# Attention score products issued two groups ahead of the probability transposes in a hybrid encoder trunk

### What does this kernel compute?

```python
q = rms_norm(q, q_gain); k = rms_norm(k, k_gain)
scores = einsum("bcqkgd,bcskd->bckgqs", q, k_band) * (HEAD_DIM ** -0.5)   # own chunk of 64 and the one before
scores = where(valid, scores - slopes * dist, NEG_INF)
m = maximum(max(scores, -1), sink)
p = exp(scores - m)
denom = sum(p, -1) + exp(sink - m)
o = einsum("bckgqs,bcskd->bcqkgd", p / denom, v_band)
```

### Which lines change?

In TensorE's program, each round issues the new tile's groups 2 and 3 ahead of transposes 0 and 1, and the next tile's groups 0 and 1 ahead of transposes 2 and 3. The first round issues group 1 of tile 1 after the transposes of the values' inputs. TensorE's list has the same instructions as before in another order; the other engines' lists are as they were, and so is every wait.

```diff
                 score_products(t, 0, 0, 3)
                 score_products(t, 1, 1, 0)
                 v_transposes(t)
+                score_products(t, 1, 1, 1)
                 return
             for g in range(4):
-                if new is not None and g < 3:
-                    score_products(t, new, s, g + 1)
-                if g == 3 and new is not None and not (isinstance(new, int) and new == NT - 1):
-                    score_products(t, new + 1, 1 - s, 0)
-                if old is not None:
-                    probs_transposes(t, old, 1 - s, g)
-            if old is not None:
-                value_products(t, old, 1 - s)
+                if new is not None and g < 2:
+                    score_products(t, new, s, g + 2)
+                if new is not None and g in (2, 3) and new < NT - 1:
+                    score_products(t, new + 1, 1 - s, g - 2)
+                probs_transposes(t, old, 1 - s, g)
+            value_products(t, old, 1 - s)
```

### Where does the old version spend its time?

One profiled execution on the slowest core, in us unless ns is written; L12 is line 12 of the kernel. 1 busy time (PEld: TensorE's weight loads), 2 busy tenths in 40 slices (PEclk: granted clock), 3 DMA queues, 4 the chain that ended last, 5 costly groups with the idle time before them and its releaser, 6 DMA issues.

```text
span 2373.3 us, 41851 instructions
## 1 busy us (share of the span) xinstructions
PE 2302.9 (97%) x16639; PEld 1898.6 (80%) x16639; DVE 1422.8 (60%) x1961; ACT 803.0 (34%) x1283; POOL 407.9 (17%) x408
## 2 busy tenths in 40 slices
PE   7999999999999999999999999889999999999999
PEld 6888877877788888888888788657888888888887
DVE  4444567776446557656765832773475576557655
ACT  5111224444224323322332522683333223323323
POOL 0000021111232111110211300342321112111110
PEclk9999989999999999999999999999999999999999
DMA  3132100002211111111112121001111211111112
GB/s 128 62 129 80 44 11 3 3 3 84 71 36 54 54 53 53 44 53 55 51 44 62 44 57 35 1 1 44 40 56 48 62 52 45 53 53 45 52 53 89
DMA packets 167187, 119.34 MB, mean 50 GB/s; under 512 B 3662, under 2 KB 164260, under 8 KB 166564
## 3 DMA queue, kind: packets, MB, share of 16 engines
q1 hardware_dynamic: 164284, 100.65, 14.2%
q0 software_dynamic: 2736, 17.04, 1.9%
q10 hardware_dynamic: 56, 0.01, 0.0%
HBM read 106.68 MB, written 10.49 MB: 49 GB/s over the span
## 4 chain that ended last, share of the span: by engine, by line
PE 93%; DVE 3%; ACT 3%; issue 1%; DMA 0%; SPq 0%; ACTq 0%; DVEq 0%
PE ps L281 35%; PE ps L405 25%; PE ps L398 15%; PE ps L1190 2%; PE ps L1212 1%; ACT probs L2075 1%; PE ps L2349 1%; PE ps L297 1%; PE ps L352 1%; PE ps L1249 1%; PE ps L1727 1%; PE ps L1388 1%; PE ps L1221 1%; PE ps L1103 0%; PE ps L1944 0%
## 5 line engine op out<-in xcount | busy, mean ns | idle before, releaser
L236 ACT CAST w_hi<-w_raw 128x1024 fp32r<-128x1024 f32 x180 | 189.3, 1052 | 816.2 <-PE ps L281 596.9
L765 DVE TENSOR_TENSOR residual<-residual,ps 128x512 f32<-128x512 f32 x448 | 299.3, 685 | 159.8 <-PE ps L405 156.0
L281 PE MATMUL ps<-h_hi,w_hi 128*128 128x512 f32 x1232 | 384.0, 393 | 4.9 <-DVE h_lo L648 3.8
L281 PE MATMUL ps<-h_lo,w_hi 128*128 128x512 f32 x1232 | 380.7, 390 | 0.0
L281 PE MATMUL ps<-h_hi,w_lo 128*128 128x512 f32 x1232 | 380.3, 390 | 0.0
L281 PEld LDWEIGHTS ps<-h_hi,w_hi 128*128 128x128 f32 x1232 | 229.7, 189 | 52.8 <-issue 4.9
L281 PEld LDWEIGHTS ps<-h_lo,w_hi 128*128 128x128 f32 x1232 | 232.0, 188 | 48.9
L281 PEld LDWEIGHTS ps<-h_hi,w_lo 128*128 128x128 f32 x1232 | 231.9, 188 | 48.7
L240 DVE TENSOR_TENSOR w_lo<-w_raw,w_hi 128x1024 fp32r<-128x1024 f32 x180 | 225.2, 1251 | 27.1 <-ACT w_hi L236 27.1
L733 POOL TENSOR_TENSOR w_sums_raw<-w_raw 128x256 f32<-128x256 f32 x64 | 52.4, 818 | 1066.8 <-DMA w_raw<-in_mlp_down 647.1
L398 PE MATMUL ps<-h_hi,w_hi 128*128 128x512 f32 x512 | 199.2, 389 | 0.0
(11 more groups left out here) (398 smaller groups left out, 3972.3 us busy)
## 6 DMA issues: line engine op xcount, KB each, us to landing
w_raw<-in_mlp_up SPq DMA_DIRECT2D x64, 512.0 KB, 4.0
w_raw<-in_mlp_down SPq DMA_DIRECT2D x64, 512.0 KB, 3.4
w_raw<-in_w_in_ab SPq DMA_DIRECT2D x26, 512.0 KB, 3.8
w_raw<-in_w_qkv SPq DMA_DIRECT2D x10, 512.0 KB, 3.9
x_in_tile<-in_x POOLq DMA_DIRECT2D x8, 512.0 KB, 7.7
x_spill<-residual POOLq DMA_DIRECT2D x1, 4096.0 KB, 12.6
w_raw<-in_w_out_ab SPq DMA_DIRECT2D x8, 512.0 KB, 4.0
w_raw<-in_w_o SPq DMA_DIRECT2D x8, 512.0 KB, 3.9
```

The source lines that it names most:

```text
L236: nc.scalar.copy(WH[:, slot], WR[:, slot]).then_inc(w_hi, 1)
L281: m = nc.tensor.matmul(acc(a_slot, half), ww, xx[:, k, half * HALF:(half + 1) * HALF], start=first, stop=last)
L765: dn_dve.done(TT(xk, xk, PS[:, bank_n, :], ALU.add), step)
```

### What were the times without the change?

| what | value |
|---|---|
| median of three runs | 2374.42 us |
| profiled execution | 2375.09 us, span 2373.3 us |
| TensorE matmul busy | 2302.9 us (97%) |
| VectorE busy | 1422.8 us (60%) |
| ScalarE busy | 803.0 us (34%) |
| GpSimd busy | 407.9 us (17%) |
| mean granted TensorE clock | 0.992 |
| score products, first and last start | 1486.3 and 1593.4 us |

### What happened to the run time?

The kernel needs nearly the same time, 0.45% less.

The changed kernel takes 2366.24 us in the median of 14 runs (2356.45 to 2377.72), the kernel before 2373.74 us in the median of 14 (2368.1 to 2384.16). The ratio is 0.9955 with a 95% interval of 0.994 to 0.997, that is 10.7 us (7 to 14) less. Forecast was 2366 us. The difference of the medians, 7.5 us, lies at the lower edge of that interval; the ratio pairs runs of one chip.

What follows compares the result with a forecast made beforehand. No engine was full; a ring of waits between TensorE, VectorE and ScalarE closed each 13.4 us attention round. Six rounds saving 1.4 to 1.7 us give about 9 us: 2374.4 - 9 is about 2365.5; predicted 2366 us, 2362 to 2373.

Steps and rivals of the forecast that it cites:

- the ring: Attention rounds: group 1 scores queue behind old values; VectorE waits 1.43 us for them, ScalarE then 1.75 us for maxima.
- 9 us or 0.4% less: Whole kernel: six rounds, those of new tiles 2 to 7, save about 9 us, reaching the end nearly whole.
- the first and the last round stay as they are: Attention: these two rounds, bound by VectorE's start and by the final copies, were to save nothing.
- A new round of 11.7 to 12.0 us: Attention: estimated length of each of six rounds after the change, 1.4 to 1.7 us less.
- The 13.4 us: Attention before the change: length of a round, from five rounds between group 1 score products at 1522.24 and 1589.08 us.
- VectorE's wait of 0.43 us ahead of group 0: Attention round: VectorE's idle time before group 0, most of which was to be saved.
- up to 1.86 us: Attention: most that VectorE's round was to fall, with group 1 and group 0 scores found done.
- ScalarE's 11.3 us plus a few tenths for the values: New attention round: ScalarE's own work, plus its remaining wait for the values and the first transposes behind them.
- The way to the other side: Attention: transposes, copies and values late every round, idle time returns, about 2377 us; chance 0.03 for slower.
- The margin of 0.34 us: Attention: VectorE's read of group 3 ended at 1542.29 us, this far ahead of the products standing there, from 1542.63 us.

### Why was the prediction right?

**The cause.** TensorE takes its instructions in order, and the next tile's group 1 scores stood behind the old tile's values, which wait for ScalarE's last copies. So in every round TensorE waited for ScalarE, VectorE for TensorE's group 1 and ScalarE for VectorE's maxima: a ring of waits. In the six middle rounds, those of new tiles 2 to 7, VectorE had waited 12.1 us for scores (9.9 us of it for group 1) and ScalarE 9.9 us for maxima; after the change these waits are 0.4 and 0.5 us in all, and the rounds take 70.91 us instead of 79.71. The runs show that group 1's place opens the ring. With group 1 alone moved the rounds took 71.42 us, and with every group moved but this one 78.01 us, with no measurable gain in the time (ratio 0.999, interval 0.9977 to 1.0004).

**The time.** Forecast were 2366 us, 9 us or 0.4% less, nearly all of it from six rounds. Measured were 2366.24 us and a ratio of 0.9955 (0.994 to 0.997), which is 10.7 us less; that the median meets the forecast to 0.3 us is luck, with runs that scatter from 2356 to 2378 us. The rounds gave 8.8 us in the first pair of traces and 9.6 us in a second look at the kernel before. From the first score products to the end two traces of before took 887.0 and 887.5 us, three of the changed kernel 877.0, 877.1 and 877.0 us. That the first and the last round stay as they are held: in the first pair of traces the part ahead of the six rounds took 34.9 us and the last round 8.0 us both times. The 1.2 us that are missing from 10.0 lie behind the six rounds: from there to the end of the span it is 772.4 and 771.2 us, and ten traces run from 770.9 to 772.4 us.

**The size of a round.** A new round of 11.7 to 12.0 us was forecast, 1.4 to 1.7 us less than 13.4; the mean is 11.82 us, 1.47 us less. The 13.4 us were a mean over rounds of two kinds, though, which the forecast didn't see. Undisturbed rounds of before took 12.88 to 13.09 us, and these fell by 1.1 to 1.4 us only. The others had, or followed, a stretch in which TensorE's granted clock stood at its lower level of 1.2 GHz. Here is one, seen in stretches of the kernel before:

```profile
1554.50:1555.00 0.50, 0.00 (x0) 0.00 (x0) 0.50 (x3) 0.50 (x2) 0.00 (x0) 0.83 0.00 0
1555.00:1556.00 1.00, 0.96 (x5) 0.99 (x6) 0.97 (x3) 1.00 (x5) 0.00 (x0) 0.50 0.00 0
...
1557.00:1558.00 1.00, 1.00 (x6) 1.00 (x8) 0.00 (x0) 1.00 (x6) 0.00 (x0) 0.50 0.00 0
```

It begins at 1554.8 us, within the last 0.3 us of TensorE's longest idle time of the round. The longest one of all, in the round behind it, is followed by no drop:

```profile
1555.04 1.09 PE L1965 MATMUL ps<-constants,probs 128*128 128x128 f32 x4 [2.16 <-ACT probs_t_b L2088]
...
1569.55 0.63 PE L1965 MATMUL ps<-constants,probs 128*128 128x128 f32 x4 [2.56 <-ACT probs_t_b L2088]
```

The first trace of before has one such round of six (14.12 us, and the one behind it took 13.80 us), the second has three (13.75 to 14.09 us). The three traces of the changed kernel have none in 18 rounds. TensorE's longest wait ahead of those transposes fell from 2.6 to 1.2 us: they wait for a copy that ScalarE makes behind its second exponentials, and these no longer come late. That the shorter waits keep the drops away is likely, but not shown. So the gain has two parts, which the forecast didn't tell apart: about 7.1 us for the ring (78.01 us, the rounds with every group but 1 moved, where the ring is whole and no clock drop fell, less 70.91) and 1.7 to 2.5 us for the clock drops (79.71 and 80.52 less 78.01). Of the 9 us forecast for the ring, then, some 2 came by luck: its saving per round was put at 1.4 to 1.7 us and is about 1.2 us, and the drops, which the 13.4 us had in them, went as well. The Trainium skill, "TensorE: Matmul & The Clock Gate", Part 1, says that a clock gate sets the array to 1.2 or 2.4 GHz by how busy TensorE has been; the rows agree in so far as each of the five drops in 60 such rounds of ten traces stood at or behind an idle time, of 2.16 us above and of 1.72 to 2.06 us in the four others, where the clock fell 1.1 to 1.3 us after its end. Of the twelve idle times of 1.7 us or more in these rounds seven were followed by no drop, so when one comes isn't settled here.

**Two more steps that missed.** VectorE's wait of 0.43 us ahead of group 0, most of which was to go in every round, is still there in the round where it was read. The other waits for group 0 did go, but they were 0.17 and 0.27 us in two rounds, and 1.79 us in the one with the low clock. So VectorE's round didn't fall by up to 1.86 us but by its wait for group 1 (1.43 us in the round that was read). And the new round was put on ScalarE's 11.3 us plus a few tenths for the values. That is the floor, 11.55 us: with VectorE's division cut to a twelfth of its columns all six rounds took 11.54 to 11.56 us. But three of the changed kernel's rounds take 11.86 to 12.27 us, because VectorE is now on the chain. Here is its part of one round, from the chain of waits of the changed kernel:

```profile
1537.17 1.15 DVE probs L2019 x4
1538.34 0.96 DVE softmax_stats L2024
...
1539.94 1.14 DVE probs L2019 x4
1541.11 0.96 DVE softmax_stats L2024
1542.09 0.80 DVE softmax_stats L2027
```

**The way to the other side.** The fear was that the fourth transposes would be held behind group 1, which needs VectorE's read of group 3. The margin of 0.34 us between that read and the products did vanish, but TensorE's wait there is at most 0.4 us and 1.1 us in all six rounds; moving group 1 alone to the same place, or behind the transposes, made no difference to the six rounds (71.42 and 71.39 us).

**What stays open.** With group 1 alone moved, the kernel timed 3.6 us under before on one chip (interval 0.2 to 6.7) and 6.4 us on another; the full change timed 10.7, 13 and 9 us under before. The traces give 8.7 and 6.7 us for the one (887.0 less 878.3 and 880.3) and 10 us for the other. The order is the same, but the exact share of the other groups' places stays open: 0.5 us by the six rounds at full clock (71.42 less 70.91), 1.3 us to the end in the same pair of traces, and more where a clock drop falls in. Ahead of the attention all these kernels have the same instructions, yet in ten traces the first score products start anywhere from 1483.6 to 1499.3 us, which is more than the whole effect and would by itself make intervals as wide as these.

### What carries over to other kernels?

When an engine idles on another and both are under 90% busy in the stretch, follow the ring to the one instruction that sits in an in-order queue behind work that waits for something else; by the traces at full clock, moving that one gave nearly all that reordering every group gave. Then ask what its neighbour's own work is, since the new round is set by the fullest engine plus what it still waits for, here two engines within 0.5 us of each other. And cut such a stretch round by round with the granted clock beside it before taking a mean, because a change that removes a gap may take a clock drop away as well, and a mean hides which of the two was worth what.

### What did the runs show of the hardware?

A VectorE instruction on 128x4 elements (the negated maxima) takes 0.16 us, but 0.69 and 0.79 us beside a GpSimd instruction. In the changed kernel, VectorE:

```profile
1539.33 0.69 DVE L2027 SCALAR_TENSOR_TENSOR softmax_stats<-softmax_stats,minus_sinks 128x4 f32<-128x4 f32 x1
...
1542.09 0.79 DVE L2027 SCALAR_TENSOR_TENSOR softmax_stats<-softmax_stats,minus_sinks 128x4 f32<-128x4 f32 x1
```

and GpSimd, in two narrower stretches of the same timeline:

```profile
1536.34 3.66 POOL L2110 TENSOR_TENSOR probs<-probs,softmax_stats 128x768 f32<-128x768 f32 x2 [5.34 <-DVE softmax_stats L2052]
```

```profile
1541.83 1.04 POOL L1896 COPY q_tile<-q_then_o 128x1024 f32 x1
```

Both times VectorE ends within 0.02 us of the end of GpSimd's instruction: 1540.02 beside 1540.00, and 1542.88 beside 1542.87. The Trainium skill, "SBUF — State Buffer", Who interferes with whom, says that a VectorE instruction with two SBUF inputs contends with a GpSimd instruction that reads SBUF, and that the port pair they share is an exclusive lock; the ends agree. In this round both cost time, since VectorE is on the chain: its next pass starts at 1539.94 us, as the first ends, and the second stands on the chain with 0.80 us. There are ten of them in the six rounds, together 5.7 us over their 0.16 us each, while in the first trace of before the same instruction lost 1.9 us. What it would be worth to avoid it wasn't tried.
